# Stick-breaking attention with blocks of 127 keys, a carried row in each block, and float32 scores of two heads in row halves

## The diff under test

Keys come in blocks of 127, in tiles of 128 rows whose row 0 is blank in keys and values (9 blocks for 1024 keys, so 14 steps for each pair of heads instead of 12). Row 0 of the softplus tile holds the sum that the later keys left; the triangle's row 0 is 1 where the rest is -1 or 0, so one matmul adds both, and its result's row 0 is the new sum. ScalarE copies that row behind each weight, and GpSimd copies it into row 0 of the next tile. The running sums R and the matmul with ones are gone. Scores are float32 matmuls of 64 rows, one head in each half of the rows, on queries scaled where the projection is taken; the splits of queries and keys are gone. Scores run two steps (of both heads) ahead in four banks. The linear attention's slots are at the steps that are not the first of their queries.

```diff
@@ -87,10 +87,13 @@
         self.semaphores.close()
 
 
-SB_MASKS = ("ones", "to_diag", "above", "same64")
+SB_MASKS = ("same64", "never", "later", "later_only")
+FAR = 1e30
+KEYS, KCOLS = P - 1, TB * P + 16
 
...
@@ -99,10 +102,23 @@
     def __init__(self, nc, stack):
         r = Region(nc, stack, "early")
         r.sb("before", [P, self.AT])
-        self.qd, self.kd = [r.sb(f"qd{h}", [P, T]) for h in range(2)], [r.sb(f"kd{h}", [P, T]) for h in range(2)]
-        self.vp = r.sb("vp", [P, T])
-        self.kS = [r.sb(f"kS{h}", [P, T], F32R) for h in range(2)]
-        self.qH, self.qL = [[r.sb(f"{n}{h}", [P, T], F32R) for h in range(2)] for n in ("qH", "qL")]
+        self.k, self.v, self.q = [], [], []
+        for n in range(2):
+            self.k.append(r.sb(f"k{n}", [P, KCOLS]))
+            self.v.append(r.sb(f"v{n}", [P, KCOLS]))
+            self.q.append(r.sb(f"q{n}", [P, T]))
+        self.raw = [r.sb(f"raw{n}", [P, T]) for n in range(4)]
+        self.size = 4 * KCOLS + 2 * T + 4 * T
+
+    def load(self, q, proj, i, done):
+
+        n = i % 2
+        whole = TB * KEYS
+        for to, at in ((self.k[n], SB_K + i * P), (self.v[n], SB_V + i * P)):
+            q.dma_start(to[:, 0:TB * P].rearrange("p (b c) -> p b c", c=P)[:, :, 1:P],
+                        proj[at:at + P, 0:whole].rearrange("p (b c) -> p b c", c=KEYS)).then_inc(done, 16)
+            q.dma_start(to[:, TB * P + 1:TB * P + 1 + T - whole], proj[at:at + P, whole:T]).then_inc(done, 16)
+        q.dma_start(self.q[n][:], proj[SB_Q + i * P:SB_Q + (i + 1) * P, :]).then_inc(done, 16)
 
 
...
@@ -318,12 +334,7 @@
             q.wait_ge(s("wc"), UN)
             for b in range(2):
                 q.wait_ge(s(f"stored{b}"), 16 * stores(b, HALF_BLOCKS + NRW + SB_BLOCKS))
-            for h in range(2):
-                for part in range(2):
-                    rows_ = slice(C * part, C * part + C)
-                    q.dma_start(e.kd[h][rows_, :], proj[SB_K + C * h:SB_K + C * h + C, :]).then_inc(s("early_in"), 16)
-                    q.dma_start(e.qd[h][rows_, :], proj[SB_Q + C * h:SB_Q + C * h + C, :]).then_inc(s("early_in"), 16)
-            q.dma_start(e.vp[:], proj[SB_V:SB_V + P, :]).then_inc(s("early_v"), 16)
+            e.load(q, proj, 0, s("early_in"))
 
...
@@ -514,7 +525,8 @@
                 if n >= 2:
                     act.wait_ge(s(f"stored{b}"), 16 * stores(b, n))
                 if mu is None:
-                    act.copy(stage[b][0:wd, :], F[b][0:wd, :]).then_inc(s(f"taken{b}"), 1)
+                    act.activation(stage[b][0:wd, :], F[b][0:wd, :], ACT.Copy, scale=C ** -0.5 if at < SB_K else 1.0
+                                   ).then_inc(s(f"taken{b}"), 1)
                 else:
                     act.activation(stage[b][:], F[b][:], ACT.Copy, scale=rest[:, mu:mu + 1]).then_inc(s("kept"), 1)
...
@@ -619,15 +631,6 @@
                 for p in range(PAIRS):
                     act.activation(pair(out, p), side(p), ACT.Identity, scale=param("gn_g", p), bias=param("gn_b", p)
                                    ).then_inc(s("affine"), 1)
-
-            def split_early():
-
-                act.wait_ge(s("bonus_mm"), UN)
-                act.wait_ge(s("wc"), UN)
-                act.wait_ge(s("early_in"), 8 * 16)
-                for h in range(2):
-                    act.copy(e.kS[h][:], e.kd[h][:]).then_inc(s("early_high"), 1)
-                    act.activation(e.qH[h][:], e.qd[h][:], ACT.Copy, scale=C ** -0.5).then_inc(s("early_high"), 1)
 
             def core(i):
...
@@ -826,8 +827,14 @@
                                        ("low64", "same64", "same32", ALU.subtract),
                                        ("low64", "low64", "below", ALU.mult)):
                     product(full[name], full[a], full[b], op)
-                for n, name in enumerate(SB_MASKS):
-                    const(lambda: dve.tensor_copy(con["sb_masks"][:, n, :], full[name]))
+                same64, never, later, later_only = [con["sb_masks"][:, n, :] for n in range(len(SB_MASKS))]
+                const(lambda: dve.tensor_copy(same64, full["same64"]))
+                const(lambda: dve.tensor_scalar(never, full["above"], -1.0, FAR, ALU.add, ALU.mult))
+                for to in (later, later_only):
+                    const(lambda: dve.tensor_scalar(to, full["to_diag"], -1.0, None, ALU.mult))
+                const(lambda: dve.memset(never[0:1, :], 0.0))
+                const(lambda: dve.memset(later[0:1, :], 1.0))
+                const(lambda: dve.memset(later_only[0:1, :], 0.0))
 
...
@@ -2103,32 +2098,36 @@
     mask = {name: con["sb_masks"][:, n, :] for n, name in enumerate(SB_MASKS)}
     DH = 64
     QC = T // HALF
-    PER = HALF // P
     CAP = 41.5
-    FAR = 1e30
-
-    UNITS = []
+
+    STEPS = []
     for c in range(QC):
-        for kb in range(PER * (c + 1) - 1, -1, -1):
-            for h in range(2):
-                UNITS.append((h, c, kb, max(0, (kb - PER * c) * P), kb == PER * (c + 1) - 1))
-    NU = len(UNITS)
-    NV = NU // 2
-    NZ, AHEAD = 4, 3
+        top = ((c + 1) * HALF - 1) // KEYS
+        for b in range(top, -1, -1):
+            STEPS.append((c, b, max(0, KEYS * b - c * HALF), min(P, (c + 1) * HALF - KEYS * b + 1), b == top))
...
+        def part(t, S):
+            i, m, c, b, off, rows, first = at(S)
+            return t[0:rows, off:HALF]
+
+        def ring(S, h):
+            return (S % 2) * 2 + h
...
+            for S in range(ALL):
+                i, m, c, b, off, rows, first = at(S)
+                for h in range(2):
+                    if not first:
+                        known = at(S - 1)[4]
+                        pool.wait_ge(s("handed"), carries(S - 1) + h + 1)
+                        pool.wait_ge(s("sp"), 2 * S + h + 1)
+                        pool.tensor_copy(E[ring(S, h)][0:1, known:HALF], row[ring(S - 1, h)][0:1, known:HALF]
+                                         ).then_inc(s("placed"), 1)
+                        gla(i * GLA_AT[NS] + GLA_AT[m] + h - 1)
 
...
@@ -2668,51 +2642,69 @@
                 act.wait_ge(s("mixed"), i + 1)
                 act.copy(ahead.hH[:, i, :], outT[:]).then_inc(s("m_high"), 1)
 
...
+            def exponential(S, h):
+                act.wait_ge(s("z"), 2 * S + h + 1)
+                if S >= 2:
+
+                    act.wait_ge(s("tri_mm"), 2 * (S - 2) + h + 1)
+                n = ring(S, h)
+                act.activation(part(E[n], S), part(Z[n], S), ACT.Exp).then_inc(s("exp"), 1)
+
+            def logarithm(S, h):
+                act.wait_ge(s("exp"), 2 * S + h + 1)
+                n = ring(S, h)
+                act.activation(part(E[n], S), part(E[n], S), ACT.Ln, bias=1.0).then_inc(s("log"), 1)
+
+            def weight(S, h):
+                act.wait_ge(s("tri_mm"), 2 * S + h + 1)
+                if S >= 2:
+
+                    act.wait_ge(s("v_mul"), S - 1)
+                n = ring(S, h)
+                act.activation(part(W[n], S), part(Z[n], S), ACT.Exp).then_inc(s("weight"), 1)
+
+            def hand_on(S, h):
+
+                off = at(S)[4]
+                if S >= 2 and not at(S - 1)[6]:
+
+                    act.wait_ge(s("placed"), carries(S - 2) + h + 1)
+                n = ring(S, h)
+                act.copy(row[n][0:1, off:HALF], Z[n][0:1, off:HALF]).then_inc(s("handed"), 1)
 
             act.wait_ge(s("eps"), 1)
-            for n in range(AHEAD):
-                logs(0, n)
-            for i in range(PAIRS):
-                units(i)
+            for h in range(2):
+                exponential(0, h)
+            for h in range(2):
+                logarithm(0, h)
+            for S in range(ALL):
+                i, m, c, b, off, rows, first = at(S)
+                if S < LAST_STEP:
+                    for h in range(2):
+                        exponential(S + 1, h)
+                    logarithm(S + 1, 0)
+                for h in range(2):
+                    weight(S, h)
+                    if S < LAST_STEP and not at(S + 1)[6]:
+                        hand_on(S, h)
+                if S < LAST_STEP:
+                    logarithm(S + 1, 1)
...
+            def softplus(S, h):
+                n = ring(S, h)
+                dve.wait_ge(s("log"), 2 * S + h + 1)
+                dve.scalar_tensor_tensor(part(E[n], S), part(E[n], S), CAP, part(Z[n], S), ALU.min, ALU.max
+                                         ).then_inc(s("sp"), 1)
...
+            def scores(S):
+                i, m, c, b, off, rows, first = at(S)
+                if i and m == 0:
+                    pe.wait_ge(s("in_qkv"), i * 5 * 16)
+                if S >= 2:
+
+                    pe.wait_ge(s("weight"), 2 * (S - 1))
+                    if not at(S - 1)[6]:
+                        pe.wait_ge(s("handed"), carries(S - 1))
+                low = c * HALF + off - b * KEYS + 1
+                masked = min(P - low, HALF - off)
+                for h in range(2):
+                    fs = slice(DH * h, DH * h + DH)
```

(56 more changed lines are left out.)

## What the kernel has to compute

```python
z = einsum('bqhd,bkhd->bhqk', q_blk, kh) * Dh ** -0.5
mask = key_pos[None, :] < q_pos[:, None]
log_1m_beta = where(mask, log_sigmoid(-z), 0.0)
between = cumsum(log_1m_beta, axis=3, reverse=True) - log_1m_beta
weights = where(mask, exp(log_sigmoid(z) + between), 0.0)
out = einsum('bhqk,bkhd->bqhd', weights, vh)
```

## Where the time went without the edit

| | |
|---|---|
| median of 3 runs | 1556.13 us (1555.08 to 1556.86) |
| profiled execution | 1550.32 us, span 1548.5 us |
| PE busy | 1466.1 us (95%) |
| DVE busy | 670.5 us (43%) |
| ACT busy | 525.2 us (34%) |
| POOL busy | 308.9 us (20%) |
| mean granted TensorE clock | 0.987 of full speed |
| first and last start of the attention's weights (L2685) | 524.5 and 729.0 us |

### One profiled run, no edit

The page is one execution under the profiler, slowest core; times in us unless marked ns, Lnnn a source line. Parts: engine busy times, 40 slices in busy tenths (PEclk is TensorE's granted clock), DMA queues, the critical chain, the costliest instruction groups (busy, mean ns, idle before and its releaser), DMA issues.

```text
span 1548.5 us, 27297 instructions
## 1 busy us (share of the span) xinstructions
PE 1466.1 (95%) x11281; PEld 1138.3 (74%) x11281; DVE 670.5 (43%) x1072; ACT 525.2 (34%) x947; POOL 308.9 (20%) x412
## 2 busy tenths in 40 slices
PE   7989989989898899999999999999999999999997
PEld 5767777767677555554777788888888888888876
DVE  6244151555653454655464424242332424242337
ACT  5423231433323476877443403021120403021132
POOL 6674615422332252523001000000000000000000
PEclk9999989999999999999999999999999999999999
DMA  6454413423224513021433302021120302111014
GB/s 201 138 149 120 127 42 97 125 59 86 70 68 109 166 25 78 6 76 62 163 109 109 109 0 95 14 68 41 38 70 0 98 10 75 34 57 51 27 60 171
DMA packets 134969, 124.10 MB, mean 80 GB/s; under 512 B 20829, under 2 KB 112154, under 8 KB 134874
## 3 DMA queue, kind: packets, MB, share of 16 engines
q1 hardware_dynamic: 88588, 92.90, 19.4%
q10 hardware_dynamic: 46286, 29.84, 6.8%
HBM read 97.88 MB, written 24.84 MB: 79 GB/s over the span
## 4 chain that ended last, share of the span: by engine, by line
PE 47%; DVE 2%; ACT 1%; DMA 1%; issue 1%; POOLq 0%; SPq 0%; DVEq 0%; ACTq 0%
PE all_ps_b L2018 22%; PE all_ps_b L1995 22%; PE all_ps_b L1585 2%; DMA bk_acc<-in_w_out 1%; POOLq L1605 0%; DVE bk_acc L1872 0%; PE all_ps_b L1988 0%; ACT bk_acc L1773 0%; DVE bk_acc L1882 0%; DVE bk_w1L L1843 0%; DVE bk_acc L1868 0%; DVE all_hL L1888 0%; DVE all_gL L1914 0%; ACT bk_rect L1804 0%; DVE bk_acc L1945 0%
## 5 line engine op out<-in xcount | busy, mean ns | idle before, releaser
L1924 DVE TENSOR_TENSOR bk_acc<-bk_acc,all_ps_b 128x512 f32<-128x512 f32 x128 | 87.9, 687 | 274.4 <-PE all_ps_b L2018 274.2
L1995 PE MATMUL all_ps_b<-all_hH,bk_w1L 128*128 128x512 f32 x512 | 200.2, 391 | 5.1 <-PE all_ps_b L2018 2.1
L2018 PE MATMUL all_ps_b<-bk_w2H,all_gL 128*128 128x512 f32 x512 | 199.4, 389 | 2.5 <-DVE all_gL L1914 2.5
L1995 PE MATMUL all_ps_b<-all_hH,bk_w1H 128*128 128x512 f32 x512 | 199.4, 389 | 0.0
L1995 PE MATMUL all_ps_b<-all_hL,bk_w1H 128*128 128x512 f32 x512 | 199.3, 389 | 0.0
L2018 PE MATMUL all_ps_b<-bk_w2L,all_gH 128*128 128x512 f32 x512 | 199.2, 389 | 0.0
L2018 PE MATMUL all_ps_b<-bk_w2H,all_gH 128*128 128x512 f32 x512 | 199.2, 389 | 0.0
L1207 PE MATMUL fr_ps_F<-fr_hH,fr_wL 128*128 128x512 f32 (+1 forms) x416 | 174.7, 420 | 6.5 <-POOL fr_wL L459 6.4
L459 POOL TENSOR_TENSOR fr_wL<-fr_raw,fr_wH 128x256 fp32r<-128x256 f32 (+1 forms) x208 | 161.9, 809 | 26.0 <-ACT fr_wH L504 22.7
L1207 PE MATMUL fr_ps_F<-fr_hL,fr_wH 128*128 128x512 f32 (+1 forms) x416 | 164.8, 396 | 0.0
L1207 PE MATMUL fr_ps_F<-fr_hH,fr_wH 128*128 128x512 f32 (+1 forms) x416 | 164.5, 395 | 0.0
(11 more groups left out here) (349 smaller groups left out, 2281.9 us busy)
## 6 DMA issues: line engine op xcount, KB each, us to landing
fr_raw<-in_w_in ACTq DMA_DIRECT2D x37, 512.0 KB, 4.2
bk_raw<-in_w_ff SPq DMA_DIRECT2D x32, 512.0 KB, 4.3
all_raw<-in_w_ff SPq DMA_DIRECT2D x32, 512.0 KB, 3.7
projected<-fr_stage ACTq DMA_DIRECT2D x39, 256.0 KB, 4.4
fr_raw<-in_w_in SPq DMA_DIRECT2D x13, 512.0 KB, 4.3
fr_xt<-in_x SPq DMA_DIRECT2D x8, 512.0 KB, 5.1
bk_acc<-in_x SPq DMA_DIRECT2D x8, 512.0 KB, 3.3
x_after_mixers<-bk_acc SPq DMA_DIRECT2D x8, 512.0 KB, 2.6
```

The source lines that it names most:

```text
L1924: dve.tensor_tensor(acc[:, j, ds], acc[:, j, ds], ybank[g % 4][:], ALU.add).then_inc(collected, 1)
L1995: m = pe.matmul(bank[s][h][:], w[s][:, k, :], a[:, k, hs], start=(k == 0 and q == 0), stop=(k == KB - 1 and q == 2))
L2018: m = pe.matmul(ybank[g % 4][:], a[:, i, ts], w[:, i, ds], start=(i == 0 and q == 0), stop=(i == FB - 1 and q == 2))
```

## A guess before measuring

TensorE was taken to set the attention's pace. A gain of 21 us over 27 full steps, less 6 us, plus 2 to 4 us from dropped splits, made about -18 us: 1540 us, between 1520 and 1562.

## On the chip

Run time went up by 1.1%.

The changed kernel takes 1573.44 us in the median of four runs (1571.62 to 1575.34), the kernel before in the same comparison 1556.0 us. The ratio is 1.0112, with a 95% interval from 1.0095 to 1.013: it is slower by about 17 us. I had predicted 1540 us.

What follows compares the result with a forecast made beforehand.

Steps and rivals of the forecast that it cites:

- The pace of a plain full step: Attention loop: a full step of 128 keys for two heads falls from 5.58 to about 4.8 us, 0.8 less.
- The list of a period in my forecast: TensorE's matmuls in one 5.58 us attention period, for each head: scores, triangle, ones and values, at 0.80 to 1.13 us.
- The sum over 27 of them: Attention stage: 0.8 us less for each of 27 full steps' worth of columns, a gain of 21 us.
- The 6 us for everything in the way: Attention stage: 6 us off the gain for 14 steps instead of 12, ScalarE's other work, and long TensorE pieces delaying copies.
- The way to a slower kernel that I gave: Attention loop does not overlap: 5.5 us steps, no gain, plus linear attention's ScalarE work, 1575 us; slower had chance 0.20.
- Its other term: In the slower case, the linear attention's work on ScalarE adds some 20 us to the attention loop.
- The 2 to 4 us from the dropped splits: Splits of queries and keys that go were to give a gain of 2 to 4 us.

## Review

### Why the prediction was wrong

**The outcome and its cause.** The changed kernel is 1.12% slower, 17 us, where I forecast 16 us faster. The main cause is the carried row: 72 copies on ScalarE, 0.40 us each in the median, between the sums of one step and the scores of the next but one, each with its handover to GpSimd and TensorE. With the copies and their waits left out the kernel took 1548.82 us, a ratio of 0.9951 to the kernel before in place of 1.0112, some 25 us less; with all of them kept but cut to one column the ratio was 1.0025. So 13 to 17 us are their length. The other 8 to 12 us are the handovers together with the 0.132 us that a copy of one column still takes (9.5 us for 72 of them); no run separates these two. TensorE's saved work is real (148.0 us busy in place of 166.6 with the loop alone), but with the row TensorE no longer sets the pace. Without the row the change would gain 0.5%, 8 us, so the row is not all that the forecast had wrong.

**The pace of a plain full step was right.** I said that it would fall from 5.58 to about 4.8 us, as two heads' float32 scores in row halves share about 1.0 us, TensorE needs about 4.2 us and eight ScalarE instructions start 0.5 us apart. Measured: 4.75 us in the first pair of heads with the loop alone, and 4.95 us with two further ScalarE casts in each step; the pair of scores 1.13 us; ScalarE starts at 739.85, 740.33, 740.80, 741.29; TensorE's share 4.02 us, the step without the row copies. The list of a period in my forecast reads one thing wrong, which its sum does not: 1.02 to 1.13 us is the time of both records of a float32 matmul together, not of each.

**The sum over 27 of them was the first step that failed.** I multiplied 0.8 us by 27, the number of full steps that all columns would make. Only 12 of 42 steps are full and unmasked, and a narrow step has all the instructions of a full one. With the linear attention put ahead of the loop in both kernels, the loop alone takes 180.0 us in the changed kernel and 175.6 us in the one before (one run of each): in place of 21 us of gain less the extra steps, a loss of 4.4 us. Over the three pairs of heads the first 512 queries, in five narrow or masked steps, take 56.2 us where four blocks took 49.4; the second 512, with all the full unmasked steps, 117.5 against 119.0. What the two added steps of each pair cost by themselves was not measured.

**The 6 us for everything in the way was the second, and the larger.** I had named it: more steps, ScalarE's other work, long TensorE pieces that hold up a copy. Interleaving the linear attention adds 233.2 - 180.0 = 53.2 us to the changed loop and 206.8 - 175.6 = 31.2 us to the old one, 22 us more; as the traced execution of the kernel before was 5.7 us shorter than its median, it may be as little as 16 us. Before, TensorE was busy 97% of the stage and waited 5.0 us in all for ScalarE, so ScalarE's work for the linear attention hardly held it up. Now TensorE is busy 84% and ScalarE 71%, and what either does for the linear attention can delay the other: TensorE waited 3.88 us for one ScalarE copy that stood behind the row copies, and ScalarE then 4.75 us for the scores behind that instruction. The 25 us of the row copies and these two steps are two cuts through the same loss and don't add up; how much of the 25 us would remain with the loop alone was not measured.

**The clock was not in the prediction.** With TensorE's work in bursts the granted clock fell to 0.50, its 1.2 GHz level, for about 44 us of the stage, where the kernel before had about 3 us. In such a stretch a pair of scores took 2.08 instead of 1.13 us. What that costs stays open, at most 22 us: added matmuls by zero weights cut the 44 us to 24 and the time stayed at 1574.89 us, while without the row copies, and no more TensorE work, it was 27 us. Of the 25 us that the copies cost, the 17 us more at half the clock may thus be up to 8.5. About 14 of the 44 us, at the start of the stage, are there without the copies as well.

**The way to a slower kernel that I gave, with 1575 us, came out close, but not for its reason.** It needed full steps of 5.5 us, and they took 4.95. Its other term, 20 us from the linear attention's work on ScalarE, is close to the 16 to 22 us by which interleaving grew dearer on all engines together; that term belonged into the sum and not into the rival. That its 1575 us lies 2 us from the result is luck. The 2 to 4 us from the dropped splits can't be told apart: the stage's start varies by 6 us between runs of the same front part.

**What was ruled out as the main cause.** Moving TensorE's other work behind the scores made the kernel slower, 1584.76 us: its wait for the row copies grew from 12.9 to 26.1 us. Leaving out the masking matmuls, for which ScalarE seemed to wait 25.1 us, gave 1570.64 us, 3 us less and within the intervals of no change; the waits then ended at the scores.

### What to carry to other kernels

When a change takes work off the engine that is full and puts a short operation on another one inside the loop, write down the new loop through all engines: what is in it twice in each step is paid there in full, and work of other streams that used to be hidden behind the full engine is paid too. Price narrow and masked steps by rows of their own, not by their columns as fractions of a full step. A copy cut to one column is a useful test of whether its length or its place in the chain costs. A wait's releaser in the profile is only the last instruction of a chain: leave that instruction out before you blame it.

### What the runs showed of the hardware

- One partition takes ScalarE as long as 128 do: the 1x512 row copy took 0.56 us beside 0.57 to 0.58 us for the exponential of the 128x512 weight; with one column the copy took 0.132 us. Between the two copies that is (559 - 132) / 511 = 0.84 ns for each column. The page "ScalarE: Activation LUTs" of the Trainium skill, section "Rules for kernel authors", counts about 0.3 us for an ACTIVATE with a bias operand and about 0.83 ns for each element. The second agrees; the fixed part was smaller in these copies, which have no bias operand, 0.13 us. Back to back, instructions of 512 columns started every 0.47 to 0.51 us here.
- Two float32 matmuls of 64 rows in the two row halves, for two heads and 512 columns, show 1.13 us together, as much as one of 128 rows alone (1.10 us, also of 512 columns, near the end of the stage).
- In the changed kernel's stage the granted clock went to 0.50 seven times. It did so within about 1.5 us of the ends of the waits of 2.58 and 3.88 us and came back to 1.00 some 7 us later; the first time, after a wait of 2.23 us and among narrow steps, it came back after 14 us, and other times it fell after waits of less than 2 us. 27 us of added work by zero weights (33 matmuls of 256 columns at 0.43 us and 15 of 512 at 0.85 us, an estimate from the rate of the 512-column rows) cost no time: 1574.89 us against 1573.44.
